# Weaving gathers and searches into the front by a plan of durations and landing times instead of a flat rate

## The diff under test

`Weave` no longer counts gathers owed at 0.40 per us of a step's cost. It keeps a clock (`now`) that each step and each gather moves on, a time to which the bus is booked (2.5 us per MB, weight blocks too), and the times at which scores were stored, searches asked for, indices made, buffers freed and gathers landed, all as numbers in the plan. A gather is placed once its planned landing is past, a search once its scores are. Costs of the steps are new (attention and convolution of group 1: 4.0 and 3.2 instead of 6 and 5), a gather costs 0.95 us, in attention 0.5 or 0.8 more. Only the order in the program changes (and, through the marks, which buffer a gather takes); the instructions are the same.

```diff
--- before.py
+++ after.py
@@ -139,50 +139,97 @@
 
     def __init__(self, gather, search):
         self.gather, self.search = gather, search
-        self.i, self.due, self.held = 0, 0.0, 0
-        self.scored, self.known, self.asked, self.route, self.piece = 0, 0, 0, 0, 1
+        self.now, self.bus, self.asks = 0.0, 0.0, 0.0
+        self.i, self.slots, self.extra = 0, FIRST_SLOTS, 0.0
+        self.asked, self.route, self.piece, self.piece_at = 0, 0, 1, 0.0
+        self.scored_at, self.asked_at, self.idx_at = [], [], []
+        self.landed, self.done_at, self.freed = [], [], []
+
+    def carry(self, megabytes):
+        self.bus = max(self.bus, self.now) + megabytes * US_PER_MB
+
+    def scored(self, routes):
+        while len(self.scored_at) < routes:
+            self.scored_at.append(self.now)
+
+    def issue(self):
+        n = len(self.landed)
+        while n < min(GATHERS, TOPK * self.route) and n - self.slots < len(self.freed):
+            self.asks = max(self.asks + ASK_US, self.idx_at[n // TOPK])
+            if n >= self.slots:
+                self.asks = max(self.asks, self.freed[n - self.slots])
+            self.bus = max(self.bus, self.asks + LANDING_US) + US_PER_MB
+            self.landed.append(self.bus)
+            n += 1
+
+    def may_ask(self):
+        n = self.asked
+        direct = n < DIRECT
+        return n < min(len(self.scored_at), self.route + 2) and self.now >= self.scored_at[n] + (0 if direct else STORE_US)
+
+    def may_search(self):
+        if self.route >= self.asked or self.i < TOPK * (self.route - 2) + 3 * self.piece - 3:
+            return False
+        if self.piece == 1:
+            return self.now >= self.asked_at[self.route] + (1 if self.route < DIRECT else LOAD_US)
+        return self.now >= self.piece_at + (2 if self.piece == PIECES - 1 else 0)
+
+    def may_gather(self):
+        if self.i >= min(GATHERS, TOPK * self.route) or self.now < self.landed[self.i]:
+            return False
+        tile, q = divmod(self.i, PER_TILE)
+        return tile == 0 or q >= 4 or self.now >= self.done_at[self.i - 4] + TOKENS_US
 
     def go_on(self):
         pieces = 0
         while True:
-            if self.asked < min(self.known, self.route + 2):
+            self.issue()
+            if self.may_ask():
                 self.search(self.asked, 0)
+                self.asked_at.append(self.now)
                 self.asked += 1
-            elif self.route < self.asked and pieces < 2 and self.i >= TOPK * (self.route - 2) + 3 * self.piece - 3:
+            elif pieces < 2 and self.may_search():
                 self.search(self.route, self.piece)
+                self.piece_at = self.now
                 self.piece += 1
                 pieces += 1
                 if self.piece == PIECES:
+                    self.idx_at.append(self.now + 1)
                     self.route, self.piece = self.route + 1, 1
-            elif self.i < min(int(self.due), TOPK * self.route):
-                if self.i == PER_TILE * (self.held + 1):
-                    self.held += 1
-                    self.due = self.i - HOLD
-                else:
-                    self.gather(self.i)
-                    self.i += 1
+            elif self.may_gather():
+                self.gather(self.i)
+                self.now += GATHER_US + self.extra
+                self.done_at.append(self.now)
+                if self.i % 4 == 1 and self.i > 4:
+                    self.freed += [self.now + 3.5] * 4
+                self.i += 1
             else:
                 return
 
     def pay(self, cost):
-        self.due += cost * GATHERS_PER_US
+        self.now += cost
         self.go_on()
-        self.known = self.scored
-        self.due = min(self.due, self.i + 4.0)
 
     def close(self):
         while self.i < GATHERS:
-            self.due = self.i + 1
+            self.now += 1.5
             self.go_on()
 
 
-
-GATHERS_PER_US = 0.40
-HOLD = 3
-COST_GLU = (7, 7, 5)
-COST_CONV = (5, 5, 4)
-COST_ATTEND = (5, 6, 6)
+US_PER_MB = 2.5
+ASK_US = 1.3
+LANDING_US = 8.0
+STORE_US = 10.0
+LOAD_US = 11.0
+TOKENS_US = 11.0
+GATHER_US = 0.95
+DIRECT = 0
+COST_GLU = (7.1, 7.1, 3.8)
+COST_OUT = (7.1, 7.1, 4.7)
+COST_ATTEND = (2.8, 4.0, 2.7)
+COST_CONV = (3.0, 3.2, 2.5)
 COST_ONORM = (1.5, 1.5, 1)
+EXTRA_US = (0.5, 0.8, 0.5)
 PIECES = 6
 ATTEND_STEPS = (19, 19, 19)
 
@@ -208,13 +255,14 @@
     pay = weave.pay
 
     def block(name, g, i, cost):
+        weave.carry(1)
         for part in range(2):
             do(name, g, i, part)
             pay(cost / 2)
 
     for g in range(GROUPS):
         do("norm", g)
-        pay(8)
+        pay(6)
         for j in range(DT):
             if j >= 1:
                 do("glu_out", g, j - 1)
@@ -237,6 +285,7 @@
             if 2 <= s < 10:
                 do("sums", g, s - 2)
         do("values_out", g, 3)
+        weave.extra = EXTRA_US[g]
         for s in range(ATTEND_STEPS[g]):
             if s < 2 * DT:
                 do("diags", g, s // 2, s % 2)
@@ -247,16 +296,19 @@
                 pay(COST_CONV[g])
             elif s == 2 * DT:
                 do("conv_end", g)
+        if g >= 1:
+            weave.slots += 2
         if mark:
             mark(("attended", g), weave.i)
+        weave.extra = 0.0
         block("gates", g, 0, COST_GLU[g])
         do("lnsum", g)
-        pay(2)
+        pay(3)
         for h in range(HEADS + 1):
             do("onorm", g, h)
             pay(COST_ONORM[g])
         do("lnsq", g)
-        pay(4)
+        pay(6)
         for j in range(DT + 1):
             if j < DT:
                 do("gates_out", g, j)
@@ -270,17 +322,17 @@
             if i >= 1:
                 do("out_out", g, i - 1)
             if i < 4:
-                block("out", g, i, COST_GLU[g])
+                block("out", g, i, COST_OUT[g])
         do("rows", g)
-        pay(6)
+        pay(7 * NT[g])
 
         def scored(h):
             do("scores_out", g, h)
-            weave.scored = PH * FIRST_TILE[g] + (h + 1 if h < PH - 1 else PH * NT[g])
+            weave.scored(PH * FIRST_TILE[g] + (h + 1 if h < PH - 1 else PH * NT[g]))
 
         first = 0
         if g == 0:
-            block("query", g, 0, 7)
+            block("query", g, 0, COST_GLU[g])
             do("query_out", g, 0)
             do("scores", g, 0)
             scored(0)
@@ -295,6 +347,8 @@
             if first <= h - 2 < PH:
                 do("scores", g, h - 2)
             pay(1)
+        if g == LIVE:
+            weave.slots += 3
         if mark:
             mark(("routed", g), weave.i)
     weave.close()
```

## What the kernel has to compute

```python
q = (xt @ w_pq).reshape(PEER_BLOCK, PEER_HEADS, 2, D_KEY_HALF)
s = jnp.einsum('thpd,hpkd->thpk', q, sub_keys)
ts, ti = lax.top_k(s, PEER_TOPK)
cand_s = (ts[:, :, 0, :, None] + ts[:, :, 1, None, :]).reshape(PEER_BLOCK, PEER_HEADS, PEER_TOPK * PEER_TOPK)
...
best_s, best_j = lax.top_k(cand_s, PEER_TOPK)
idx = jnp.take_along_axis(cand_i, best_j, axis=-1)
g = jax.nn.softmax(best_s, axis=-1)
u = expert_u[idx]
act = jax.nn.gelu(jnp.einsum('thkd,td->thk', u, xt))
w = g * act
return jnp.einsum('thk,thkd->td', w, expert_v[idx])
```

## Baseline

| | |
|---|---|
| median of 3 runs | 2635.13 us (2633.28 to 2635.76) |
| the profiled execution, its own time | not listed apart from these runs |
| its span in the profile | 2626.6 us |
| TensorE matmul busy | 1794.8 us (68%) |
| VectorE busy | 1459.4 us (56%) |
| ScalarE busy | 716.9 us (27%) |
| GpSimd busy | 730.1 us (28%) |
| chain that ended last | TensorE 42%, DMA 38%, VectorE 8%, issue 5%, ScalarE 3%, GpSimd 2% |

### One profiled run, no edit

One profiled execution on the slowest core, in us unless ns is written; L12 is line 12 of the kernel. 1 busy time (PEld: TensorE's weight loads), 2 busy tenths in 40 slices (PEclk: granted clock), 3 DMA queues, 4 the chain that ended last, 5 costly groups with the idle time before them and its releaser, 6 DMA issues.

```text
span 2626.6 us, 30003 instructions
## 1 busy us (share of the span) xinstructions
PE 1794.8 (68%) x10772; PEld 1218.2 (46%) x10772; DVE 1459.4 (56%) x4012; ACT 716.9 (27%) x1607; POOL 730.1 (28%) x650
## 2 busy tenths in 40 slices
PE   8998898468995767798777676778656433233333
PEld 7877686346663544476555454556544100000000
DVE  1048101346556867666544357887345776577764
ACT  1245301022345654521112135654111100011000
POOL 0000000213332423342222233334222544344442
PEclk9999998789997988899888787877887655566655
DMA  4420245878998877999999999999999999999996
GB/s 168 144 96 1 95 145 190 342 302 349 420 421 340 330 260 284 373 411 421 417 372 364 383 420 411 386 393 406 377 407 422 420 421 420 366 421 421 421 421 280
DMA packets 134851, 882.75 MB, mean 336 GB/s; under 512 B 16688, under 2 KB 23216, under 8 KB 32304
## 3 DMA queue, kind: packets, MB, share of 16 engines
q0 software_dynamic: 92880, 673.75, 63.4%
q1 hardware_dynamic: 24448, 171.37, 17.0%
q10 hardware_dynamic: 17376, 35.72, 3.9%
HBM read 860.80 MB, written 19.98 MB: 335 GB/s over the span
## 4 chain that ended last, share of the span: by engine, by line
PE 42%; DMA 38%; DVE 8%; issue 5%; ACT 3%; POOL 2%; ACTq 0%; SPq 0%; DVEq 0%; POOLq 0%; another core or an unknown queue 0%
DMA uv<-in_exp_uv,idx 25%; PE psum L580 17%; PE psum L856 10%; PE psum L876 6%; PE psum L594 3%; DMA kT<-in_exp_uv,idx 3%; DMA v<-in_exp_uv,idx 2%; POOL uv L554 2%; DMA xs<-hx 2%; DVE uv L1521 2%; DMA scs<-work 1%; DMA srch<-scs 1%; DMA w<-in_wts 1%; ACT L899 1%; DMA w<-in_exp_uv,idx 1%
## 5 line engine op out<-in xcount | busy, mean ns | idle before, releaser
L554 POOL DMA_INDIRECT uv<-in_exp_uv,idx x490 | 559.7, 1142 | 1544.2 <-PE psum L856 926.7
L1521 DVE CUSTOM_DVE_ANT_0 uv<-uv,xs 128x1024 f32<-128x1024 f32 x490 | 594.2, 1223 | 419.6 <-DMA uv<-in_exp_uv,idx 381.8
L856 PE MATMUL psum<-uv,wst 128*32 128x512 f32 x1960 | 425.7, 857 | 404.1 <-DVE wst L1498 376.7
L580 PE MATMUL psum<-xn,w 128*128 128x256 f32 (+1 forms) x3072 | 596.2, 354 | 19.7 <-DMA w<-in_wts 15.9
L580 PEld LDWEIGHTS psum<-xn,w 128*128 128x128 f32 x3072 | 518.7, 197 | 119.4 <-issue 46.5
L856 PEld LDWEIGHTS psum<-uv,wst 128*32 128x32 f32 x1960 | 74.9, 137 | 583.7 <-DVE wst L1498 426.0
L1173 ACT ACTIVATE small<-small 128x4 f32<-128x4 f32 x160 | 32.8, 205 | 801.8 <-DVE small L1521 795.2
L856 PE MATMUL psum<-v,wst 128*32 128x512 f32 x296 | 145.0, 898 | 59.9 <-DVE wst L1498 59.9
L856 PE MATMUL psum<-kT,wst 128*32 128x512 f32 x148 | 116.4, 973 | 91.8 <-DVE wst L1498 91.2
L899 ACT ACT_TABLE_LOAD x122 | 156.5, 1283 | 29.6 <-issue 18.0
L1521 DVE CUSTOM_DVE_ANT_0 v<-v,xs 128x1024 f32<-128x1024 f32 x74 | 90.3, 1222 | 71.4 <-DMA v<-in_exp_uv,idx 54.8
(11 more groups left out here) (174 smaller groups left out, 2413.2 us busy)
## 6 DMA issues: line engine op xcount, KB each, us to landing
w<-in_wts SPq DMA_DIRECT2D x144, 1024.0 KB, 9.5
xs<-hx ACTq DMA_DIRECT2D x80, 128.0 KB, 11.1
w<-in_caches SPq DMA_DIRECT2D x8, 1024.0 KB, 9.9
uv<-in_exp_uv,idx POOLq DMA_INDIRECT x490, 16.6
srch<-scs ACTq DMA_DIRECT2D x40, 128.0 KB
scs<-work ACTq DMA_DIRECT2D x16, 256.0 KB, 8.9
u<-in_keys SPq DMA_DIRECT2D x3, 1024.0 KB, 9.8
hx<-y ACTq DMA_DIRECT2D x5, 512.0 KB, 8.6
```

The costliest lines, as they stand in the source:

```text
L554: nc.gpsimd.indirect_dma_start(out=uv[SLOT[m]], out_offset=None, in_=exp_uv, in_offset=bass.IndirectOffsetOnAxis(ap=idx[k % IDX_RING][:, 4 ...
L580: last = nc.tensor.matmul(bank(n)[:, part * T:(part + 1) * T], wslot[position(n) % W_RING][:, k, part * P:(part + 1) * P], rows_of[:, k, : ...
L856: last = nc.tensor.matmul(psum[32 * j:32 * j + 32, s, :], wst[k % 2][:, j, :], uv[SLOT[item_of(4 * k + j)]][:, D + s * 512:D + (s + 1) * 512],
L1521: nc.vector.tensor_tensor_reduce(row, row, xs[:, j, :], 1.0, 0.0, ALU.mult, ALU.add, a_dot[k % 2][:, j:j + 1]).then_inc(dots, 1)
```

## Timing with the edit

New time over old: 1.0123, so slower.

The change made the kernel slower: 2669.65 us median (2666.61 to 2670.84) against 2635.45 us, a ratio of 1.0123 with a 95% interval of 1.0108 to 1.0139, 34 us. The forecast was 2590 us in 2525 to 2648, so the direction and the range both missed.

The account below looks back on a forecast made before the run. Held in turn by 882.75 MB at 421 GB/s (2097 us) and by transfers falling short in the front (30, 73 and 22, together 125 us). Of these 45 us return: 2635 - 45 = 2590 us, range 2525 to 2648.

Parts of the forecast that it names:

- What bounds the kernel: Whole run: 882.75 MB at 421 GB/s take 2097 us; bytes the transfers miss early are paid at the end.
- Attention, without weight loads, gets more gathers: Attention of group 1, 790 to 1050 us: more gathers per step; of 73 us lost, at most 67 us idle.
- The blocks with 1 MB of weights get fewer gathers: Projections, with 1 MB per block: the plan moves gathers away from them; no loss in us was given.
- GpSimd waits for buffers because they are used up late: Attention of group 1: GpSimd waited 160.6 us for TensorE to free a buffer; denser placement attacks that.
- A third of the 125 us comes back, most of it in attention: Three front stretches lose 30, 73 and 22 us against 421 GB/s, together 125; a bit over a third, 45 us, returns.
- Only 256 gathers can run before group 1 is scored: First two tiles: only their 256 gathers can run before group 1's scores, so later blocks must run faster.
- The way to a slower kernel that the prediction named: Front: gathers placed before their rows land stall VectorE and TensorE; 30 us lost again, 2665 us; chance of slower 0.22.

## Looking back

### Why the prediction was wrong

**The main cause.** The kernel ends when its 882.75 MB have moved, and from about 1050 us to the end the transfers run near their highest rate, 421 GB/s. The new plan placed fewer gathers in the program while the front of group 1 ran, so their buffers were used up later, GpSimd could ask for the next ones later, and the transfers idled. With the change 185.3 MB had moved by 900 us, with the kernel before 214.2 MB. Put into time lost against 421 GB/s, the transfers lost 395 us ahead of group 1's attention instead of 370, 89 us in it instead of 74, and 87 us behind it in both kernels. Before rounding these make the 41 us by which the spans in the profiles differ; the medians differ by 34 us. Two runs show it from both sides. With the planned landing time of a gather set to 4 us instead of 8, and nothing else, the new plan took 2614 us beside 2632 for the kernel before. With the old flat rate lowered from 0.40 to 0.25 gathers per us up to the end of group 1's attention, the old kernel took 2664 us, about the change's loss without the change, and again with 86 us lost behind the attention. With the planned landing of 4 us only up to the end of group 1's attention the ratio to before was 1.0034 instead of the change's 1.0123, with 4 us only after it 1.0134: most of the loss against before arises up to the end of that attention. One part stays open: 11 us were lost before 525 us (139 instead of 148 GB/s up to there), and neither the planned landing of 4 us (137 GB/s) nor the two gates on the searches at 0 (134) brought them back there.

**What bounds the kernel: right.** That bytes missed early are paid at the end at 421 GB/s held within 2 us: 16.6 MB were missing at 2000 us, 39 us at that rate, and the spans differ by 41 us.

**"Attention, without weight loads, gets more gathers": this step failed.** It was read from the new step costs, 7.2 instead of 11 us, and from the bus price of 2.5 us per MB. But the plan lets a gather in by its planned landing, and that waits for a planned buffer: four of nine come free together, and 15.3 us on the plan's clock pass (3.5 + 1.3 + 8 + 2.5) before the next gather may be placed. The plan was bound by its own buffer cycle, at 4.4 us per gather, not by its bus. Attention of group 1 got 48 gathers, where the old rate placed 73, and all stages up to group 1's scores got 203 instead of 249. The attention moved 49 MB at 238 GB/s instead of 77 MB at 300. These counts follow from the code alone, so running the rule of the plan would have shown the deficit before the run.

**"The blocks with 1 MB of weights get fewer gathers" was put at nothing, and it was the larger term.** The prediction took the placement as moved from these blocks to attention and gave the poorer blocks no price. The stages ahead of group 1 had 10 gathers instead of 24, those of group 1 ahead of its attention 43 instead of 59, and 26 of the 41 us were lost there. The blocks behind attention got more, 102 instead of 93.

**The landing time was not the error in itself.** With the change the gathers from 790 to 1050 us landed in 9.8 us at the median, and the plan's 8 + 2.5 us is close to that. Two things can have made a fitting number harmful. The plan's durations are too short: it has group 1's output at 1133 us and group 2's at 1667, and on the chip their h was stored at 1215 and 1818 us, so a spacing that is right on the plan's clock comes out wider on the chip. And the plan treats a gather placed too early as forbidden, though placing somewhat early costs only short waits: at 4 us VectorE waited 138 us for gathers between 525 and 1050 us instead of 59, and the kernel was faster by 1.8% (a ratio of 0.9941 to before instead of 1.0123). The share of each of the two was not measured. The Trainium skill says on the page "PSUM — Partial Sum Buffer", section "Engine vs sequencer instructions", that the queues of ScalarE, VectorE and GpSimd are strictly first in, first out. The runs are in line with it: the order of the program, and with it the choice of buffers, moved this kernel between 2614 and 2689 us with the same instructions on every engine.

**"GpSimd waits for buffers because they are used up late": right as a mechanism, and the change went the wrong way on it.** Its waits for TensorE to use up a buffer, from 525 to 1350 us, rose from 499 to 596 us. The Trainium skill, page "Perfetto Trace Analysis", section "Optimization Strategy", reads repeated gaps on the engine that should be saturated as a possible lack of buffers. The traces agree that GpSimd waited for buffers; here, with the same nine of them up to the end of group 1's attention, it was the time of their return that changed.

**"A third of the 125 us comes back, most of it in attention": wrong in the place as well.** Even the run with the planned landing at 4 us, 2614 us, had the same 300 GB/s in its attention of group 1 as the kernel before. By the rates it lost as much as the kernel before up to the end of that attention (about 444 us each) and won behind it, 70 instead of 87 us, most of that from 1310 to 1580 us (407 instead of 386 GB/s, 13 us).

**"Only 256 gathers can run before group 1 is scored": right, and it sets the price of placing too early.** The way to a slower kernel that the prediction named, gathers placed ahead of their data that hold up the front until the routes run out, is real but was not what the change did. It appears with the planned landing at 0 us: 134 gathers in attention, 341 GB/s there, group 1's h stored at 1406 instead of 1289 us, then GpSimd 169 us without an index, and 2683 us in all. That the named time, 2665 us, lies near the measured 2670 is chance.

**Late searches, the rival that the prediction did not name: refuted as the cause.** The new plan starts a search only 10 us after its scores are stored and 11 us after they are asked back, and the first gather came at 476 instead of 465 us. With these two gates at 0 it came at 465 us again, but the kernel took 2689 us, more than with them, and VectorE's wait for scores from 440 to 800 us rose from 27 to 65 us.

**The range** reached only to 2648 us, since the loss was priced as a stall of at most 30 us; the change could move the fill of the transfers over 500 us of the front, and runs of the new plan with other constants spread over 75 us.

### What to carry to other kernels

Where a fixed order of the program feeds a shared, nearly saturated resource, run the ordering rule itself first and count what it places by each stage, beside the old count: the count by the end of attention (101 against 156) would have warned here. It is a warning and not a measure: 137 gathers by then gave 2614 and 2641 us, depending on what came behind, 156 gave 2632, and 213 gave 2683. Placing late and placing early are both paid, by idle transfers on one side and by a late front that dries up the work on the other, so in such a plan the landing time is worth sweeping, and a measured latency is only the start: here 8, 4 and 0 us gave 2670, 2614 and 2683 us. A front that finishes earlier (154 us here) is no gain in itself when the bytes behind it are what ends last.

### What the runs showed that was not expected

The effect of the plan is not additive. In ratios to before, the planned landing of 4 us only up to the end of group 1's attention took 1.0123 to 1.0034, only after it to 1.0134, which is no gain within the intervals, and in both halves to 0.9941. So the second half was worth 0.9%, some 24 us, behind a well fed first half and nothing behind a sparse one. In time lost against 421 GB/s behind that attention, the 4 us there brought 102 down to 70 us behind the well fed half, and 87 down to 76 behind the sparse one, where 94 instead of 89 us were lost in the attention itself. Why it depends so on the first was not tried.
